# A mixture of experts run two by two: the odd expert of a pair in the lower 64 rows

## What was changed

Experts are taken as pairs k = (2k, 2k+1). The odd member's gate and up rows change places, so that both members' activations fill one 128-row tile, which is turned once; both maps are turned once. In lower, the two members (instead of the two output halves) work side by side, and the scatter adds 128 rows, one output half after the other. The two output halves go through one `expert_out` buffer in turn. Slabs come as raise 2k+1, raise 2k+2, four slabs of down for pair k. Three PSUM banks rotate between the raise, lower and gather steps. Half of the gather copies go to VectorE.

```diff
+def raised(e):
+
+    k, v = divmod(e, 2)
+    return 12 * k + 4 if v else max(12 * k - 4, 0)
+
+
+def lowered(k):
+
+    return 12 * k + 12 if k < PAIRS - 1 else MOE_SLABS - 4
...
+        def raise_bank(e):
+
+            return bank[(e // 2 + e % 2) % 3]
+
+        def lower_bank(k, c):
+
+            return bank[(k + 2 + c) % 3]
...
+                raise_loads(0)
+                for k in range(PAIRS):
+                    raise_loads(2 * k + 1)
+                    if k < PAIRS - 1:
+                        raise_loads(2 * k + 2)
+                    for h in range(2):
+                        for v in range(2):
+                            moe_load(lowered(k) + 2 * h + v, down_w[2 * k + v, h])
...
+                def out_high(k, c):
+                    if c == 0:
+                        moe_wait(act, layer, "moe_lowered", k + 1)
+                    else:
+                        moe_wait(act, layer, "moe_used", lowered(k) + 4)
+                    moe_wait(act, layer, "moe_map_ready", k + 1)
+                    if k or c:
+                        moe_wait(act, layer, "moe_scattered", 2 * k + c)
+                    nc.scalar.activation(expert_out[:, 0, :], lower_bank(k, c)[:], ACT.Copy,
+                                         scale=slot_gate[:, k % 2:k % 2 + 1]).then_inc(S["moe_out_high"], 1)
...
+                def lower_pair(k):
+
+                    last = k == PAIRS - 1
+
+                    def chunk(c, kk):
+
+                        h, at = divmod(kk, 2)
+                        for v in range(2):
+                            down = moe_slab(lowered(k) + 2 * h + v, 2)
+                            ins = mm(lower_bank(k, c)[rows_of_member(v), :], act_t[:, kk, rows_of_member(v)],
+                                     down[:, at, 512 * c:512 * (c + 1)], start=kk == 0, stop=kk == 3)
+                        return ins
+
+                    moe_wait(pe, layer, "moe_turned_copied", k + 1)
+                    if k < PAIRS - 2:
+                        moe_wait(pe, layer, "moe_xg_even", 2 + k + 1)
+                        moe_wait(pe, layer, "moe_xg_odd", 2 + k + 1)
+                    for c, kk in [(c, kk) for kk in range(4) for c in range(2)] if last else \
+                            [(c, kk) for c in range(2) for kk in range(4)]:
+                        ins = chunk(c, kk)
+                        if c == 0 and kk == 3:
+                            ins.then_inc(S["moe_lowered"], 1)
+                        if c == 1 and kk % 2:
+                            ins.then_inc(S["moe_used"], 2)
+
+                def scatter_pair(k, c):
+
+                    moe_wait(pe, layer, "moe_map_ready", k + 1)
+                    moe_wait(pe, layer, "moe_out_ready", 2 * k + c + 1)
+                    for half in range(HALVES):
+                        for split_ in range(2):
+                            ins = mm(acc[half][c][:], slot_to_token[:, k % 2, half * P:(half + 1) * P],
+                                     expert_out[:, split_, :], start=False, stop=False)
+                    ins.then_inc(S["moe_scattered"], 1)
...
-                for e in range(EXPERTS):
-                    raise_expert(e)
-                    if e:
-                        turn_expert(e - 1)
-                    if e < EXPERTS - EPG:
-                        if e:
-                            moe_wait(pe, layer, "moe_act_gated", e)
-                        gather_step(e // EPG + 1, e % EPG, bank[(e + 1) % 2] if e else bank[2])
-                    if e >= 2:
-                        scatter_expert(e - 2)
-                    if e:
-                        lower_expert(e - 1)
-                turn_expert(EXPERTS - 1)
-                scatter_expert(EXPERTS - 2)
-                lower_expert(EXPERTS - 1)
-                scatter_expert(EXPERTS - 1)
+                for h in range(2):
+                    raise_expert(0, h)
+                for k in range(PAIRS):
+                    for h in range(2):
+                        raise_expert(2 * k + 1, h)
+                    if k < PAIRS - 2:
+                        if k:
+                            moe_wait(pe, layer, "moe_out_ready", 2 * k)
+                        gather_step(k // 2 + 1, 2 * (k % 2), bank[(k + 2) % 3])
+                        moe_wait(pe, layer, "moe_act_gated", 2 * k + 1)
+                        gather_step(k // 2 + 1, 2 * (k % 2) + 1, bank[k % 3])
+                    if k:
+                        scatter_pair(k - 1, 1)
+                    turn_slots(k)
+                    if k < PAIRS - 1:
+                        raise_expert(2 * k + 2, 0)
+                    turn_act(k)
+                    if k < PAIRS - 1:
+                        raise_expert(2 * k + 2, 1)
+                    lower_pair(k)
+                    scatter_pair(k, 0)
+                scatter_pair(PAIRS - 1, 1)
```

More of the change, by code:

```diff
@@ L103 @@
 MOE_SLOTS = 16
[L106 to L113, removed]
+PAIRS = EXPERTS // 2
+def raised(e):
[3 more added lines that the diff above has]
+    return 12 * k + 12 if k < PAIRS - 1 else MOE_SLABS - 4
 C_ID = 0
@@ L159 @@
 MOE_COUNTS = {"moe_used": MOE_SLABS, "moe_one_hot": HALVES * EGROUPS, "moe_gathered": 4 * EGROUPS,
-              "moe_xg_ready": 4 * EGROUPS - 2, "moe_xg_odd": 2, "moe_hot_ready": HALVES * EXPERTS}
+              "moe_xg_even": 2 * EGROUPS, "moe_xg_odd": 2 * EGROUPS, "moe_hot_ready": HALVES * EXPERTS}
 MOE_COUNTS |= {f"moe_in{i}": 16 * len(range(i, MOE_SLABS, MOE_SLOTS)) for i in range(MOE_SLOTS)}
-MOE_COUNTS |= {f"moe_{name}": EXPERTS for name in """silu_done act_gated turned turned_copied map_ready out_high out_ready scattered""".split()}
+MOE_COUNTS |= {f"moe_{name}": EXPERTS for name in """silu_done act_gated out_high out_ready scattered""".split()}
+MOE_COUNTS |= {f"moe_{name}": PAIRS for name in """hot_turned map_ready turned turned_copied lowered""".split()}
 SEMAPHORES += list(MOE_COUNTS)
@@ L327, in build @@
         flat = proj[:].rearrange("p a n -> p (a n)")
-        silu_e, act_e = (flat[SLOTS:P, FFE * i:FFE * (i + 1)] for i in range(2))
+        silu_e, act_e = (flat[:, FFE * i:FFE * (i + 1)] for i in range(2))
         place = route[:, 3, :]
@@ L345, in by_slab, with rows_of_member @@
             return t.rearrange("s (p c) -> s p c", c=FFE // P)
+        def rows_of_member(v):
+            return slice(SLOTS * v, SLOTS * (v + 1))
+        def raise_bank(e):
+            return bank[(e // 2 + e % 2) % 3]
+        def lower_bank(k, c):
+            return bank[(k + 2 + c) % 3]
         def act_chunk(t, c):
@@ L537, in moe_load, with raise_loads @@
                     sp.dma_start(dst, src).then_inc(S[f"moe_in{m % MOE_SLOTS}"], 16)
[L539 to L545, removed]
-                    if e:
-                        for h in range(2):
-                            moe_load(first_down(e - 1) + h, down_w[e - 1, h])
+                def raise_loads(e):
+                    for h in range(2):
+                        moe_load(raised(e) + 2 * h, gate_w[e, h])
+                        if e == 0 and h == 0:
+                            load(b + L_O + 3, rows_of(A["w_o_2"][layer], 6, 2, 0, D))
+                        moe_load(raised(e) + 2 * h + 1, up_w[e, h])
+                raise_loads(0)
[6 more added lines that the diff above has]
+                            moe_load(lowered(k) + 2 * h + v, down_w[2 * k + v, h])
                 def late_load(e, t):
@@ L1026, in silu @@
                 def silu(e):
-                    moe_wait(act, layer, "moe_used", first_pair(e) + 4)
-                    if e:
[L1029 to L1034, removed]
-                        .then_inc(S["moe_turned_copied"], 1)
@@ L1037, in out_copied @@
-                def out_copied(e):
-                    moe_wait(act, layer, "moe_used", first_down(e) + 2)
-                    moe_wait(act, layer, "moe_map_ready", e + 1)
-                    if e:
-                        moe_wait(act, layer, "moe_scattered", e)
-                    nc.scalar.activation(expert_out[:, 0, :], bank[2][:], ACT.Copy, scale=slot_gate[:, e % 2:e % 2 + 1])\
-                        .then_inc(S["moe_out_high"], 1)
+                    moe_wait(act, layer, "moe_used", raised(e) + 4)
@@ new lines, in silu, with act_copied @@
+                    if e >= 2:
+                        moe_wait(act, layer, "moe_act_gated", e - 1)
+                    own, other = rows_of_member(e % 2), rows_of_member(1 - e % 2)
+                    nc.scalar.activation(silu_e[own], raise_bank(e)[other, :], ACT.Silu).then_inc(S["moe_silu_done"], 1)
+                def act_copied(k):
+                    moe_wait(act, layer, "moe_turned", k + 1)
+                    if k:
+                        moe_wait(act, layer, "moe_used", lowered(k - 1) + 4)
+                    nc.scalar.copy(act_t[:], bank[3][:].rearrange("p (c s) -> p c s", c=FFE // P))\
+                        .then_inc(S["moe_turned_copied"], 1)
@@ L1057, in _ @@
[L1057 to L1060, removed]
+                    gathered_even(0, f, bank[f])
```

(147 more changed lines are left out.)

34 lines of the change are left out of this document (13 added, 21 removed).

## The program it belongs to

```python
gates = jnp.sum(jax.nn.one_hot(e_idx, N_EXPERTS) * wts[..., None], axis=1)
hg = jnp.einsum('nd,edf->nef', xt, w_gate)
hu = jnp.einsum('nd,edf->nef', xt, w_up)
act = jax.nn.silu(hg) * hu * gates[:, :, None]
out = jnp.einsum('nef,efd->nd', act, w_down)
```

## Where the time went without the edit

| what | before |
|---|---|
| median of 3 runs | 1165.38 us |
| profiled execution: its time, its span | 1164.87 us, 1163.1 us |
| TensorE busy | 1073.0 us (92%) |
| raise, L2278, mean of one matmul record | 593 ns, two side by side |
| SiLU, L1030 | 589 ns |
| product with up, L1321 | 1082 ns |
| high part, L1042; low part, L1339 | 687 ns; 751 ns |

### Its profile

One profiled execution on the slowest core, in us unless ns is written; L12 is line 12 of the kernel. 1 busy time (PEld: TensorE's weight loads), 2 busy tenths in 40 slices (PEclk: granted clock), 3 DMA queues, 4 the chain that ended last, 5 costly groups with the idle time before them and its releaser, 6 DMA issues.

```text
span 1163.1 us, 15867 instructions
## 1 busy us (share of the span) xinstructions
PE 1073.0 (92%) x6103; PEld 743.2 (64%) x6103; DVE 562.8 (48%) x1054; ACT 419.8 (36%) x750; POOL 89.3 (8%) x114
## 2 busy tenths in 40 slices
PE   6999998999999999896999999979889699999995
PEld 5899977899999787674444443358767544444332
DVE  5754375766666556756222222274684722222224
ACT  5355435545455345732111111143474321111111
POOL 1200000000000011510000000011151000000000
PEclk9999998999999998997999999989989899999998
DMA  8743353545554442338999999943241889999993
GB/s 297 253 145 109 100 189 110 181 160 201 185 186 170 139 131 107 110 137 347 421 420 420 420 420 418 418 158 119 78 149 70 361 349 421 418 420 420 420 420 132
DMA packets 81684, 294.55 MB, mean 253 GB/s; under 512 B 7253, under 2 KB 40387, under 8 KB 56915
## 3 DMA queue, kind: packets, MB, share of 16 engines
q1 hardware_dynamic: 79456, 289.29, 64.6%
q10 hardware_dynamic: 1394, 2.18, 0.5%
q0 software_dynamic: 768, 2.19, 0.5%
HBM read 292.59 MB, written 1.05 MB: 252 GB/s over the span
## 4 chain that ended last, share of the span: by engine, by line
PE 78%; DVE 9%; DMA 5%; ACT 5%; issue 3%; POOL 0%; ACTq 0%; DVEq 0%; SPq 0%; POOLq 0%
PE bank L2278 16%; PE bank L2287 8%; PE bank L1846 7%; PE bank L1848 7%; PE bank L1847 7%; PE bank L1901 4%; PE bank L1902 4%; PE bank L1903 4%; PE bank L1776 4%; PE bank L2265 3%; PE bank L2310 3%; PE bank L1935 2%; DMA k_t<-in_w_up 2%; DMA raw<-in_w_in 2%; PE bank L1919 2%
## 5 line engine op out<-in xcount | busy, mean ns | idle before, releaser
L1092 DVE TENSOR_TENSOR lo<-raw,hi 128x2048 fp32r<-128x2048 f32 (+3 forms) x79 | 168.4, 2149 | 71.1 <-ACT hi L688 70.7
L688 ACT CAST hi<-raw 128x2048 fp32r<-128x2048 f32 (+3 forms) x79 | 140.1, 1795 | 50.8 <-PE bank L1848 47.2
L1901 PE MATMUL bank<-xs,hi 128*128 128x256 f32 x448 | 129.2, 288 | 6.5 <-DVE lo L1092 3.5
L1846 PE MATMUL bank<-hi,xs 128*128 128x512 f32 (+2 forms) x312 | 125.8, 403 | 8.2 <-DVE gates L1586 5.5
L1321 DVE TENSOR_TENSOR proj<-bank,proj 64x512 f32<-64x512 f32 x32 | 34.6, 1082 | 204.1 <-PE bank L2300 191.6
L1902 PE MATMUL bank<-xs,hi 128*128 128x256 f32 x448 | 128.1, 286 | 0.0
L1903 PE MATMUL bank<-xs,lo 128*128 128x256 f32 x448 | 128.0, 286 | 0.0
L1848 PE MATMUL bank<-lo,xs 128*128 128x512 f32 (+2 forms) x312 | 119.1, 382 | 0.0
L1847 PE MATMUL bank<-hi,xs 128*128 128x512 f32 (+2 forms) x312 | 119.0, 381 | 0.0
L1901 PEld LDWEIGHTS bank<-xs,hi 128*128 128x128 f32 x448 | 87.3, 195 | 8.2 <-DVE lo L1092 4.0
L1030 ACT ACTIVATE proj<-bank 64x512 f32<-64x512 f32 x32 | 18.8, 589 | 202.4 <-PE bank L2279 202.4
(11 more groups left out here) (278 smaller groups left out, 2081.4 us busy)
## 6 DMA issues: line engine op xcount, KB each, us to landing
raw<-in_w_up SPq DMA_DIRECT2D x40, 1024.0 KB, 5.4
raw<-in_w_in SPq DMA_DIRECT2D x28, 1024.0 KB, 5.3
moe_w<-in_w_gate SPq DMA_DIRECT2D x24, 1024.0 KB, 16.1
moe_w<-in_w_up SPq DMA_DIRECT2D x24, 1024.0 KB, 17.6
moe_w<-in_w_down SPq DMA_DIRECT2D x24, 1024.0 KB, 16.4
raw<-in_w_down SPq DMA_DIRECT2D x19, 1024.0 KB, 6.7
raw<-in_w_gate SPq DMA_DIRECT2D x10, 1024.0 KB, 13.1
raw<-in_w_o SPq DMA_DIRECT2D x8, 1024.0 KB, 4.8
```

The source lines that it names most:

```text
L688: nc.scalar.copy(high(n)[:, 0:size], raw[:, n % RING, 0:size]).then_inc(S["hi_done"], 1)
L1092: tt(low(n)[:, 0:size], raw[:, n % RING, 0:size], high(n)[:, 0:size].bitcast(F32), ALU.subtract).then_inc(S["lo_done"], 1)
L1846: mm(out_, lhs_hi, rhs_hi, start=first, stop=False)
L1901: mm(dst, wh[:, k, col], x_hi, start=k == 0, stop=False)
```

## Forecast, written ahead of the run

The weights' arrival was taken to bound the stage's end, so TensorE's saving is lost. Each layer ends 0.5 to 1 us later, the first layer's serial half about 2.3 us; summed, 2 us or so: 1167.0 us, 1163.0 to 1169.5.

## Measured

Change in run time: +0.81%.

The kernel after takes 1176.62 us (median of 8 runs, 1170.50 to 1181.62) against 1165.53 us before (8 runs, 1164.02 to 1170.66). The medians are 11.1 us apart, the means 9.4 us. The ratio is 1.0081, with a 95% interval of 1.0057 to 1.0104: the kernel became slower.

What follows compares the result with a forecast made beforehand.

Steps and rivals of the forecast that it cites:

- the loads bind: At the end of an expert stage the weights' arrival sets the time, with DMA share 1.01 at 420 GB/s.
- the saving before them: Before the wait for the last raise, TensorE saves an estimated 0.6 us a pair, 5 us a layer.
- step 1: Ahead of the last raise, TensorE's saving of 5 us a layer only lengthens the wait of about 1.2 us.
- step 2: In the order of loads, slabs are only reordered, no byte is moved, and the last raise keeps its place.
- the serial second output half: End of the first layer: the second half follows the delayed first in series, about 2.3 us later than before.
- the last pair's bare chain: Behind the last raise's slab nothing hides this chain: about 19 us instead of 18.3.
- The other side: Loads have more slack, the 5 us a layer partly reaches the last raise: 1161 us; faster by over 0.2%: chance 0.2.

## Afterwards

### Why the prediction was right in its main mechanism and wrong in its size

**The main cause.** The kernel became 0.81% slower (1.0057 to 1.0104) because the end of each expert stage is set by the arrival of the weights, which the change does not hasten, while more is left to do behind the last slabs. A stage, counted from its first raise to the closing of the accumulators behind its last scatter, became 4.1 and 4.3 us longer: by a second output half in series, a last pair whose steps nothing hides, matmuls at a lower clock behind new waits for slabs, and, in the second stage, weights that came later. The order by pairs does save TensorE time: with half of the weight bytes left out, a stage takes 209.5 us, against 214.0 us for the old order with the same loads. With all bytes it takes 219.9 us (the mean of the two stages) against 215.7 us. So loads add 10.4 us to the new order and 1.7 us to the old.

**The forecast was 1167.0 us, with 1163.0 to 1169.5; measured were 1176.62 us.** It expected a loss of about 2 us in the likeliest case, where the means of the runs show 9.4 us, and gave a loss of over 0.2% a chance of only 0.35.

**Right: the loads bind, and the saving before them is lost.** The prediction put TensorE's saving at 5 us a stage and held all of it lost. With halved loads the last raise's second half starts 190.13 us after the first raise of the second stage in the new order and 195.81 us in the old, so the saving up to there is 5.7 us. With full loads none of it is left: there the figures are 200.11 and 197.17 us, and in the first stage 197.28 and 197.30. The loads' rate is 420 GB/s at a DMA share of 1.01 in both kernels. The Trainium skill, page HBM Reference, section Specifications (TRN2), says that a core streaming alone gets about 425 GB/s, bounded by its 16 DMA engines; the trace agrees with 420.

**Wrong step 1: the saving "only lengthens" the wait for the last raise, and every duration was taken at full clock.** That wait was 1.2 us before and all but went: 0.15 us in the first stage after the change, none in the second. TensorE waited earlier, in the next-to-last pair's lowering, which takes 6.96 us from its first record to its scatter with halved loads, but 11.69 and 13.68 us with full ones. The lowering and half a raise are then still to be done before the last raise's second half, and behind the waits the granted clock fell. In the second stage the waits show as idle times of 0.39, 0.56 and 1.72 us; from 1134 to 1138 us the clock was 0.66, and the last 22 matmul records of that lowering took 7.06 us, against 5.36 us in the first stage at full clock. These 1.7 us put off the last raise, whose weights were there by then. In the first stage the drop came later: the last scatter took 2.29 us to the closing instead of 1.13, 1.2 us more. When that lowering was made to take its slabs one by one, the last raise of the second stage was 1.7 us earlier and waited for its own slab again, but the drop moved to the last pair's lowering, whose first records took 1.09 instead of 0.64 us, and the stages kept nearly their length (219.4 and 219.5 us; 1174.53 us in all). The Trainium skill, page TensorE: Matmul & The Clock Gate, section HAM oscillation — how this bites in real kernels, describes such a chain for longer waits than these: a wait for loads, then a lower clock for the work after it. The traces agree with the chain: with halved loads the clock is 1.00 through the end of the second stage.

**Wrong step 2, in the second stage: "the last raise keeps its place in that order", and so its slab its time of arrival.** In the first stage that held (197.28 us after the first raise, with 0.15 us of waiting, against 197.30). In the second stage weights came later: the last down slab of the next-to-last pair 1.29 us later than in the first stage of the same execution. With the next-to-last lowering taken slab by slab, where the last raise waited for its slab, that slab came 198.41 us after the first raise instead of 197.17, 1.2 us later at the same mean rate (and in the first stage of that execution 0.7 us later). In part this is seen: summed over stretches, the stream of the second stage is there 0.2 MB behind from its first 20 us on, 0.5 us at 420 GB/s. The rest stays open, and one execution of each kernel does not tell the new order from chance here.

**Right, but too small: the serial second output half.** In the first stage the prediction gave it 2.3 us; it cost 2.9 us from scatter to scatter, as the scatter took 1.2 us instead of 0.9 and hand-overs of 0.3 us were left out of this term. The first stage shows this cleanly, as the last outputs there stand behind the split of a slab of the next layer: counted from the first raise, the wait for that slab ends at 209.77 us and the scatter behind it starts at 214.80 us in both kernels (by chance as closely as that). The difference is all behind that: 2.89 us to the second scatter, and 1.16 us because it ran at a lower clock, together 4.05 us. With the next-to-last lowering taken slab by slab, a buffer of its own for that half took a further 1.9 us off each stage, and the kernel came to 1170.10 us, ratio 1.0013 (0.9993 to 1.0034).

**About right: the last pair's bare chain in the second stage.** From the last raise's second half to the closing the prediction had about 19 us instead of 18.3; measured were 19.65, so 1.4 us more. The second stage then sums to 1.2 (later weights) + 1.7 (slow lowering) + 1.4 (chain) = 4.3 us, the first to 2.9 (second half) + 1.2 (slow scatter) = 4.1 us; the 1.2 us of later weights is borrowed from the execution with the lowering slab by slab. Of these 8.4 us the prediction's terms come to some 3, of which its sum kept 2; the clock is the largest term that it lacked, 2.9 us, and the later weights the next, 1.2 us.

**The other side.** The prediction's strongest way to a faster kernel was that the loads had slack. They have none: only with half the bytes did the new order win, with 1155.40 us against 1163.08 us for the old order with the same loads.

### What to carry to other kernels

When an engine is always busy and the loads are saturated as well, ask which of them the engine is waiting for at the end of the stage, and count the work that can only be done behind the last bytes; here 5.7 us saved ahead of that point in each stage were worth nothing, and the coarser grain of pairs left more behind it. Near the end of a stream let the last outputs have buffers of their own instead of one in turn. Price the work behind a new wait at the clock that TensorE gets there, not at that of the busy middle.

### What the runs showed of the hardware

A lower clock of TensorE came behind short waits, and not always at the same place. In the second stage after the change no single idle time for slabs in the next-to-last lowering was longer than 1.72 us, yet the granted clock then averaged 0.66 over 4 us. In the first stage nearly the same waits (the last of 1.42 us) left it at full, and it fell only at the end of the stage. With that lowering taken slab by slab the clock was 0.50 over 2 us, that is 1.2 of 2.4 GHz, after 4 us in which TensorE was busy for 1.20 and then 0.82 us of 2. These 4 us alone do not explain it: in the kernel after, in the same place of the second stage, TensorE was busy for 1.38 and then 0.63 us of 2, and with halved loads for 1.21 and then 0.81, and both times the clock stayed at 1.00. What went before them in the slow case, and not with halved loads, are idle times for slabs of 1.34 and 0.87 us; what else decides it stays open. So removing one wait moved the slow stretch rather than ending it; with halved loads it was gone.
